# Turning the hidden tile after the first conventional piece of a feed-forward step, and six smaller reorderings

## What was changed

Six things change their place. PE transposes the hidden tile after `c` of group 0 and no longer after `b11`. DVE forms `hid_lo` ahead of `sum_z` and no longer after the remainder of `w`. At the end of a step DVE drains and adds the sums after one remainder of a down piece (before: three), with two remainders ahead of the gate sums and two ahead of the hidden product. ACT's high part of `u` of group 0 moves from the end of a turn to the head of the next. In the first step `hidden_first` goes ahead of `early(0)`, and the mixtures are split in a block. The running total `ungated` of the first block is cleared by DVE in two halves, and no longer by GpSimd.

```diff
-TURN_AFTER = ("b11", 0)
+TURN_AFTER = ("c", 0)
@@ ACT, gate_up_his
+                sum_hi(i, "u", 0)
                 hidden_hi(i + done + 1)
                 piece_hi(i, "b21", 0)
                 sum_hi(i, "w", 0)
@@ ACT, ahead of the loop and in it
-            def mixture_hi(k):
-
+            splits(f + UP + AHEAD + 1, f + UP + AHEAD + 3)
+            for k in range(GROUPS):
                 act.wait_ge(mixed_raw, GROUPS * (1 if done else 0) + k + 1)
                 act.activation(mixed_hi[k][:, :, :, :], mixed_tiles[k][:, :, :, :], ACT.Copy).then_inc(mixed_hi_ready, 1)
-
-            splits(f + UP + AHEAD + 1, f + UP + AHEAD + 2)
-            mixture_hi(0)
-            mixture_hi(1)
-            splits(f + UP + AHEAD + 2, f + UP + AHEAD + 3)
-            mixture_hi(2)
             splits(f + UP + AHEAD + 3, a)
-            if not done:
-                act.wait_ge(cleared, 1)
             early_his(0, 0)
             early_his(0, 1)
-            sum_hi(0, "u", 0)
             with act.Fori(0, FFN_STEPS - 2) as i:
                 gate_up_his(i)
                 down_his(i)
                 early_his(i + 1, 0)
                 sums_out(i, 2)
                 early_his(i + 1, 1)
-                sum_hi(i + 1, "u", 0)
                 sums_out(i, 3)
@@ GpSimd
-            pool.wait_ge(emb_spilled, 16)
-            pool.memset(ungated[:, :, :], 0.0).then_inc(cleared, 1)
@@ DVE, middle
                 sum_low(i, "u", 0)
+                hidden_lo(i + done + 1)
                 sum_z(i, 0)
                 piece_low(i, "b21", 0)
                 sum_low(i, "w", 0)
-                hidden_lo(i + done + 1)
                 piece_low(i, "c", 1)
@@
-                down_lows(i, (0, 1, 2))
+                down_lows(i, (0,))
                 drain_forms(i)
                 up_sums(i)
-                down_lows(i, (3,))
+                down_lows(i, (1, 2))
                 gate_sums(i)
-                down_lows(i, (4, 5))
+                down_lows(i, (3, 4))
                 hidden_next(i)
-                down_lows(i, (6, 7))
+                down_lows(i, (5, 6, 7))
@@ DVE, ahead of the loop
+            def clear(t):
+
+                if not done:
+                    link(dve.memset(ungated[:, t, :], 0.0))
+
-            rests(f + UP + 2, f + UP + 4)
-            mixed_rest(0)
-            rests(f + UP + 4, f + UP + 5)
+            rests(f + UP + 2, f + UP + 3)
             mix_operands(2)
-            rests(f + UP + 5, f + UP + 6)
-            mixed_rest(1)
-            rests(f + UP + 6, f + UP + 7)
-            mixed_rest(2)
-            rests(f + UP + 7, a)
+            rests(f + UP + 3, f + UP + 4)
+            for k in range(GROUPS):
+                mixed_rest(k)
+            rests(f + UP + 4, f + UP + 6)
+            if not done:
+                dve.wait_ge(emb_spilled, 16)
+            clear(0)
+            rests(f + UP + 6, a)
+            clear(1)
+            hidden_first()
             early(0)
-            hidden_first()
             with dve.Fori(0, FFN_STEPS - 2) as i:
```

More of the change, by code:

```diff
@@ L489, in build @@
         y_ready, sub_ready, sub_squared = sem("y_ready"), sem("sub_ready"), sem("sub_squared")
-        pool_step, cleared = sem("pool_step"), sem("cleared")
+        pool_step = sem("pool_step")
         x_ready, x_cols, x_squared = sem("x_ready"), sem("x_cols"), sem("x_squared")
```

## The computation

```python
# first block (D_FF = 5632)
h2 = rms_norm(x, g_norm2) * (1 + sc2) + sh2
ffn = (jax.nn.silu(h2 @ w_gate) * (h2 @ w_up)) @ w_down
x = x + gt2 * ffn
# second block (D_FF_2 = 5632)
y = _rms(h, norm_ffn_g_2)
h = h + (jax.nn.silu(y @ w_gate_2) * (y @ w_up_2)) @ w_down_2
```

## Where the time went without the edit

| What | Value |
|---|---|
| median of three runs | 2306.26 us (2304.68 to 2307.26) |
| the profiled execution, its own time | 2307.26 us |
| its span in the profile | 2305.5 us |
| TensorE (PE) busy | 2224.5 us, 96% of the span |
| VectorE (DVE) busy | 1935.3 us, 84% |
| ScalarE (ACT) busy | 1363.0 us, 59% |
| GpSimd (POOL) busy | 91.2 us, 4% |
| chain that ended last | PE 47%, DVE 21%, issue 11%, ACT 3% |

### Profiler output for the unedited kernel

One profiled execution on the slowest core, in us unless ns is written; L12 is line 12 of the kernel. 1 busy time (PEld: TensorE's weight loads), 2 busy tenths in 40 slices (PEclk: granted clock), 3 DMA queues, 4 the chain that ended last, 5 costly groups with the idle time before them and its releaser, 6 DMA issues.

```text
span 2305.5 us, 30974 instructions
## 1 busy us (share of the span) xinstructions
PE 2224.5 (96%) x10284; PEld 1767.6 (77%) x10284; DVE 1935.3 (84%) x2190; ACT 1363.0 (59%) x1688; POOL 91.2 (4%) x125
## 2 busy tenths in 40 slices
PE   6999999999999999999999999999999999999998
PEld 3577657787887877877878887878777787887786
DVE  4376878989999999999985998599999999999765
ACT  3333466465676666667655444556666676676654
POOL 1101030000000000000011000000000000000020
PEclk9999999999999999999999999999999999999999
DMA  9999995865665656666646555666666666565554
GB/s 390 414 356 373 403 359 192 320 223 192 195 200 188 200 191 198 194 198 200 204 151 210 174 189 165 193 229 198 195 195 197 199 200 202 194 199 190 188 180 149
DMA packets 131566, 518.23 MB, mean 225 GB/s; under 512 B 14496, under 2 KB 20256, under 8 KB 118304
## 3 DMA queue, kind: packets, MB, share of 16 engines
q1 hardware_dynamic: 121552, 449.11, 58.9%
q0 software_dynamic: 9216, 67.11, 7.1%
q10 hardware_dynamic: 720, 0.99, 0.1%
HBM read 512.96 MB, written 4.19 MB: 224 GB/s over the span
## 4 chain that ended last, share of the span: by engine, by line
PE 47%; DVE 21%; issue 11%; ACT 3%; DVEq 1%; DMA 0%; ACTq 0%
PE ps L2499 26%; PE ps L2677 18%; DVE sum_w_lo L1697 5%; DVE w_lo L1690 3%; DVE sum_raw L1715 2%; DVE sum_raw L1736 2%; ACT w_hi_more L984 2%; DVE w_lo L1973 2%; DVE raw L1721 1%; ACT w_hi L984 1%; DVE raw_more L1721 1%; PE ps L2487 1%; PE ps L2641 1%; DVE hid_lo L1678 1%; DVE gate L2242 1%
## 5 line engine op out<-in xcount | busy, mean ns | idle before, releaser
L984 ACT ACTIVATE w_hi<-raw 128x1024 fp32r<-128x1024 f32 (+1 forms) x432 | 447.8, 1048 | 345.7 <-PE ps L2677 252.8
L1973 DVE TENSOR_TENSOR w_lo<-raw,w_hi 128x1024 fp32r<-128x1024 f32 (+1 forms) x242 | 292.9, 1219 | 151.9 <-ACT w_hi L984 147.3
L2677 PE MATMUL ps<-w_hi,fm_hi 128*128 128x512 f32 (+1 forms) x840 | 332.6, 396 | 3.2 <-DVE w_lo L1973 1.7
L2677 PE MATMUL ps<-w_lo,fm_hi 128*128 128x512 f32 (+1 forms) x864 | 335.4, 388 | 0.0
L864 ACT ACTIVATE sum_w_hi<-sum_raw 128x1024 fp32r<-128x1024 f32 x180 | 189.7, 1054 | 196.6 <-DVE sum_raw L1715 141.1
L2677 PE MATMUL ps<-w_hi,fm_lo 128*128 128x512 f32 (+1 forms) x776 | 300.9, 388 | 0.0
L1690 DVE TENSOR_TENSOR w_lo<-raw,w_hi 128x1024 fp32r<-128x1024 f32 x180 | 218.3, 1222 | 58.5 <-ACT w_hi L984 53.5
L1690 DVE TENSOR_TENSOR w_lo<-raw,w_hi_more 128x1024 fp32r<-128x1024 f32 x180 | 216.5, 1221 | 11.8 <-ACT w_hi_more L984 7.3
L984 ACT ACTIVATE w_hi_more<-raw 128x1024 fp32r<-128x1024 f32 x198 | 201.8, 1048 | 35.5 <-DVE raw L1721 29.6
L1697 DVE TENSOR_TENSOR sum_w_lo<-sum_raw,sum_w_hi 128x1024 fp32r<-128x1024 f32 x180 | 219.6, 1220 | 2.3
L2677 PEld LDWEIGHTS ps<-w_hi,fm_hi 128*128 128x128 f32 x840 | 158.5, 189 | 59.5 <-issue 24.5
(11 more groups left out here) (399 smaller groups left out, 4625.5 us busy)
## 6 DMA issues: line engine op xcount, KB each, us to landing
raw<-in_w_up SPq DMA_DIRECT2D x152, 512.0 KB, 3.5
raw<-in_w_down SPq DMA_DIRECT2D x132, 512.0 KB, 3.6
ada_raw<-in_w_ada POOLq DMA_DIRECT2D x64, 1024.0 KB, 10.7
raw<-in_w_in SPq DMA_DIRECT2D x120, 512.0 KB, 4.2
raw<-in_w_gate SPq DMA_DIRECT2D x112, 512.0 KB, 3.6
raw<-in_w_out SPq DMA_DIRECT2D x64, 512.0 KB, 3.6
raw_more<-in_w_gate SPq DMA_DIRECT2D x64, 512.0 KB, 3.5
raw_more<-in_w_down SPq DMA_DIRECT2D x44, 512.0 KB, 3.5
```

The lines of the kernel that those rows point to most:

```text
L984: act.activation(hi_tile(like)[:, :, 0:width], raw_tile(like)[:, :, 0:width], ACT.Copy).then_inc(hi_ready, 1)
L1973: dve.tensor_tensor(lo_tile(p)[:, :, 0:width], raw_tile(p)[:, :, 0:width], hi_tile(p)[:, :, 0:width], ALU.subtract).then_inc(lo_dve, 1)
L2677: last = pe.matmul(banks[t][:, 0:width], a, b, start=kt == 0 and k == 0, stop=kt == kts - 1 and k == 2)
```

## Forecast, written ahead of the run

TensorE and VectorE were taken to run in lockstep. Per turn 2.84 + 1.2 - 1.05 = 3.0 us, rounded to 2.8, times 20 gave 56 us; 2306 + 56 = 2362 us, range 2338 to 2374 us.

## Timing with the edit

The kernel now needs 3.2% more time.

The changed kernel took 2380.63 us (median of four runs, 2379.41 to 2381.45) against 2306.76 us for the kernel before on the same chip: ratio 1.032, 95% interval 1.0302 to 1.0338. That is slower, as forecast, but by 74 us and not by 56, and above the range of 2338 to 2374 us. The span of the profiled execution grew from 2305.5 to 2377.9 us, by 72.4 us.

A forecast was written before the change was run, and what follows sets the result against it.

The forecast's parts named there:

- VectorE's restart: In each feed-forward turn, VectorE resumes at the remainder of b21 after 1.82 us idle; delaying it delays TensorE's later waits equally.
- the layer starts: At each layer's start, moving the hidden product forward can spare a 3.3 us wait, clears occupy VectorE; counted as even.
- rounding down: Per turn, the sum of 3.0 us was cut to 2.8 us for what idle may absorb; times 20, 56 us.
- the piece: In each turn, one conventional piece put ahead of the transposes delays VectorE's restart by 2.84 us.
- 1.2 for `sum_z`: In each turn, sum_z comes after VectorE's restart instead of filling the time before it: one more pass, about 1.2 us.
- the ScalarE split: In each turn, hid_lo can start right after hid_hi, without ScalarE splitting b21 in between: about 1.05 us gained.
- The earlier drain of the sums: In each turn, it gains nothing and puts the second down remainder close to its use: a few tenths at most.
- The strongest way to the other side: VectorE's idle at a step's end and TensorE's slack before b21 absorb the delay, 3.3 us wait vanishes: about 2303 us; faster 0.03.

## Review

### Why the prediction was right in its direction and too small

**Main cause.** The kernel became slower mainly because the transposes of the hidden tile now stand behind the conventional piece `c`, which adds 2.72 us to every turn. The prediction said that TensorE and VectorE run in lockstep in the 20 feed-forward turns, and that putting a conventional piece `c` ahead of the transposes delays VectorE's restart by as long as that piece takes. The runs bear this out. With the place of the transposes alone changed in the kernel before, the kernel took 2361.07 us against 2308.06, ratio 1.0235; a turn grew by 2.72 us, from 63.98 to 66.70, and VectorE's idle time ahead of the remainder of `b21` by 2.71 us, from 1.82 to 4.53. With that place alone undone in the changed kernel, the time fell from 2380.63 to 2329.04 us and a turn from 67.17 to 64.47. In the traces the move alone lengthens the span by 54.1 us (2305.5 to 2359.6), out of 72.4 us for the whole change.

The mechanism is a loop. The remainder of `b21` and `hid_lo` depend on the copy `hid_hi` or on ScalarE work queued behind it, and `hid_hi` depends on the transposes. From there VectorE issues pass behind pass, and TensorE's waits late in the turn are for exactly those passes. TensorE then reaches the next transposes later by the whole delay.

**Where it failed: the layer starts.** The prediction counted the start of a layer as even: the moved hidden product was to spare a wait of 3.3 us and the clears to cost about as much. The wait for `hidden` did vanish, but with the whole part ahead of the loops put back the kernel took 2372.14 us, 8.5 us less and within the range forecast; in its trace the first layer's start became 5.8 us shorter and the second's 5.0 us, 10.8 us in all, part of the 5.8 because the granted clock stayed at 1.00 there in that execution. What I missed is written in the kernel's waits: the first hidden product (`hidden_first`) waits until TensorE has used the last piece of the first step's products. In the second layer, put ahead of `early(0)` (the first sums and remainders of the loop), it holds up VectorE for 7.90 us while TensorE is still busy, and then TensorE waits 3.89 us for the remainder that `early(0)` would have formed in that time. With this order alone undone the stretch between the layers became 4.0 us shorter.

The Trainium skill, Perfetto Trace Analysis, "Per-instruction lifecycle", says that ScalarE and VectorE serve their instructions strictly in order. The trace agrees: VectorE stood idle 7.90 us at `hidden_first` and, with `early(0)` put ahead, ran that same work in this time.

In the first layer the same order is not the cost. TensorE waits 4.12 us there too, but with the order undone the first copy of the hidden tile came 1.9 us later, not earlier. VectorE has two clears of 1.76 us each ahead of it, and TensorE waits 0.82 and 1.52 us within the first step's products, which it did not before. How the cost divides between clears and mixtures there stays open.

**Where it failed: rounding down.** The sum for a turn, 2.84 us for the piece, 1.2 for `sum_z` and 1.05 back for the ScalarE split, came to 3.0 us, and was rounded to 2.8 for what idle time might absorb. A turn grew by 3.19 us, from 63.98 to 67.17; over 20 turns the 0.39 us between 2.8 and 3.19 are 7.8 us. Of the 3.19, 2.72 is the piece (2.84 was a little too much) and 0.40 is `hid_lo` ahead of `sum_z`, measured with it alone put back (66.77 against 67.17 us). Idle time absorbed nothing; it grew, from 1.82 us to 2.72 us twice. The two terms for the order, 1.2 - 1.05 = 0.15 us, were mis-sized; they measured 0.40.

**What held.** The earlier drain of the sums was said to gain nothing and to cost a few tenths a turn at most. All new orders other than the transposes' place have 0.49 us a turn, 0.40 of it from `hid_lo`; the 0.1 us that is left holds the drain, and was not divided further. The strongest way to the other side, that VectorE's idle time at the end of a turn absorbs the delay, did not happen.

The parts nearly add up. Taken one at a time, the spans of the profiled executions give 54.1 us for the transposes' place, 9.1 us for `hid_lo` (2377.9 to 2368.8) and 10.8 us for the layer starts, together 74.0 against 72.4 us. The medians give 53.0, 8.3 and 8.5, together 69.8 against 73.9 us.

### What to carry to other kernels

When two engines run in lockstep, follow the loop once around: an operation that releases the other engine should stand as early in its queue as its inputs allow, because other work put ahead of it can return in full in each turn. Here one piece of 2.7 us did, in a kernel whose TensorE was 96% busy. Before an operation is moved up in an in-order queue, read what it waits for: if that comes later than the inputs of the work that it passes, the whole queue stands still behind it.

### What the hardware showed beside this

A short wait of TensorE costs more than its row shows. TensorE's idle time for VectorE grew by 2.25 us a turn (from (16.9 + 7.1) / 20 = 1.20 to (50.1 - 4.1 - 3.9 + 19.6 + 7.2) / 20 = 3.45 us), the turn by 3.19 us; the rest stands as busy time, which grew by 2244.1 - 2224.5 = 19.6 us with the same 10284 matmuls. One wait of the kernel before shows most of it:

```profile
1081.71 0.39 PE L2499 MATMUL ps<-w_lo,fm_hi 128*128 128x512 f32 x1
1083.00 0.50 PE L2499 MATMUL ps<-w_hi_more,mixed_hi 128*128 128x512 f32 x1 [0.91 <-DVE w_lo L1690]
1083.34 0.39 PE L2499 MATMUL ps<-w_hi_more,mixed_lo 128*128 128x512 f32 x1
1083.57 0.40 PE L2499 MATMUL ps<-w_lo,mixed_hi 128*128 128x512 f32 x1
```

In a stream the next matmul starts after 0.23 us, though a row is 0.39 us long. Ahead of a wait the whole row counts as busy, 0.16 us more, and behind it the row is 0.50 us and the next start comes after 0.34 us, 0.11 more. That makes 0.27 us a wait, and about 0.8 us for the three more waits of a turn; both are estimates from these rows.

The granted clock also differed at the second layer's start. Windows of 4 us of TensorE and the other engines (window, its length, busy times, then PEclk, DMA share, GB/s), before and after:

```profile
1542.00:1546.00 4.00, 4.00 (x21) 3.35 (x20) 3.02 (x4) 3.57 (x4) 0.00 (x0) 1.00 0.21 87
```

```profile
1579.20:1583.20 4.00, 4.00 (x11) 3.17 (x12) 3.94 (x4) 1.80 (x2) 0.00 (x0) 0.57 0.07 8
```

Before, TensorE had stood idle 2.30 us and went on at 1.00, that is 2.4 GHz; after, it had stood idle 3.89 us and the clock was mostly at its lower level, 1.2 GHz, with a mean of 0.57. 4.00 us at 0.57 in place of 1.00 are about 1.7 us of the second layer's start, an estimate; with `early(0)` put back ahead, the wait was 0.47 us and the clock 1.00, so these are part of the 4.0 us that came back there. That the clock follows how busy TensorE has been is what the Trainium skill, TensorE: Matmul & The Clock Gate, "What's actually happening", states. The trace agrees in these two windows.

The length of one wait does not settle the clock here. In the first layer it was low behind the wait in both kernels (0.61 before, 0.62 after), so little of the difference comes from it there. But ahead of one and the same matmul there, a wait of 3.21 us was followed by 0.50 in the kernel before with the transposes alone moved, and a wait of 3.26 us by 1.00 in the changed kernel with the part ahead of the loops put back:

```profile
540.14:544.14 4.00, 4.00 (x9) 3.13 (x10) 2.14 (x2) 0.00 (x0) 0.00 (x0) 0.50 0.10 41
```

```profile
541.50:545.50 4.00, 3.96 (x22) 3.39 (x23) 1.04 (x1) 0.05 (x1) 0.00 (x0) 1.00 0.15 59
```
